# Low parts of eleven expert pages moved from POOL to VectorE, and four edits of order in the expert, attention and convolution stages

## The diff under test

Low parts: page (2, 1) and part 1 of units 4, 7, 10, 14, 17, 20, 24, 27, 30 and 34 go from POOL to VectorE, issued two units ahead at the end of VectorE's work for a unit; TensorE then waits for both parts. The page (0, 1) is split in two halves, as (0, 0) was. In neighbourhood attention a small exponential on ScalarE stands ahead of the loop. In differential attention the page split at pass 3 stands behind the last pass, and the factor lambda is folded into the scaling of the second map. In the convolution two modulation products come one page later.

```diff
@@ -223,10 +223,15 @@
             n = LANDED[u, part]
             return sem(f"expert_page_in_{n % SLOTS}"), 16 * (n // SLOTS + 1)
 
+        BY_VECTOR = [(2, 1)] + [(u, 1) for u in range(3, 36) if u not in MOD_UNITS]
+        BY_POOL = [(u, part) for u in range(2, NUNIT) for part in range(2) if (u, part) not in BY_VECTOR]
+
         def low_done(u, part):
             if (u, part) in EARLY:
                 return sem("expert_early_low"), EARLY.index((u, part)) + 1
-            return s_mlo, 2 * (u - 2) + part + 1
+            if (u, part) in BY_VECTOR:
+                return sem("expert_vector_low"), BY_VECTOR.index((u, part)) + 1
+            return s_mlo, BY_POOL.index((u, part)) + 1
 
         def low_parts(u, part):
             if u == NUNIT - 1 and part == 0:
@@ -673,6 +678,8 @@
                 .then_inc(sem("iota"), 1)
             for u in range(2, NUNIT):
                 for part in range(2):
+                    if (u, part) not in BY_POOL:
+                        continue
                     pool.wait_ge(s_mhi, 2 * u + part + 1)
                     if u < NUNIT - 1:
                         p_.tensor_tensor(PAIRL[u % 2][:, part].rearrange("p k n -> p (k n)"), expert_raw(u, part),
@@ -1124,7 +1131,8 @@
                 hi = PAIRH[u % 2].rearrange("p a (k n) -> p k a n", k=KD)
                 lo = PAIRL[u % 2].rearrange("p a k n -> p k a n")
                 if 0 in ks:
-                    pe.wait_ge(*low_done(u, 1))
+                    for part in range(2):
+                        pe.wait_ge(*low_done(u, part))
                     if u > 1:
                         pe.wait_ge(s_ghid, u - 1)
                     if u % NE8 == 0:
@@ -1146,14 +1154,16 @@
                 ps, x = PS[GATE_UP[u % 2]], (XGH[0], XGL[0])
                 if (u, part) == (0, 0):
                     pe.wait_ge(s_xl, 1)
-                    pe.wait_ge(sem("expert_first_half_low"), 1)
+                if u == 0:
+                    pe.wait_ge(sem("expert_first_half_low"), part + 1)
                 else:
                     pe.wait_ge(*low_done(u, part))
                 hi = PAIRH[u][:, part, :].rearrange("p (k n) -> p k n", k=KD)
                 lo = PAIRL[u][:, part]
                 for k in range(KD):
-                    if (u, part, k) == (0, 0, KD // 2):
-                        pe.wait_ge(s_xl, 2)
+                    if (u, k) == (0, KD // 2):
+                        if part == 0:
+                            pe.wait_ge(s_xl, 2)
                         pe.wait_ge(*low_done(u, part))
                     last = mm3x(ps[:, part * S:(part + 1) * S], [a[:, k, :] for a in x], [w[:, k, :] for w in (hi, lo)],
                                 k == 0, k == KD - 1)
@@ -1400,8 +1410,8 @@
                 mod_product(MOD_AT["cin"] - 1 + q)
             for q in range(4):
                 linear(PA["cin"] + 8 + q, opened(pe, "cb", q), Y)
-                if q < 2:
-                    mod_product(MOD_AT["cin"] + 3 + q)
+                if 1 <= q < 3:
+                    mod_product(MOD_AT["cin"] + 2 + q)
             for q in range(4):
                 ps = opened(pe, "cout", q)
                 if q == 0:
@@ -1620,13 +1630,16 @@
             routing_exp()
             act.wait_ge(s_page, PA["ctx_ff"])
             gathered_hi(0, 0)
-            act.wait_ge(*expert_in(0, 0))
-            for half in range(2):
-                cols = slice(half * PAGE // 2, (half + 1) * PAGE // 2)
-                f(PAIRH[0][:, 0, cols], expert_raw(0, 0)[:, cols], ACT.Copy)\
-                    .then_inc(s_mhi if half else sem("expert_first_half_high"), 1)
+            def split_halves(part):
+                act.wait_ge(*expert_in(0, part))
+                for half in range(2):
+                    cols = slice(half * PAGE // 2, (half + 1) * PAGE // 2)
+                    f(PAIRH[0][:, part, cols], expert_raw(0, part)[:, cols], ACT.Copy)\
+                        .then_inc(s_mhi if half else sem("expert_first_half_high"), 1)
+
+            split_halves(0)
             gathered_hi(0, 1)
-            expert_split(0, 1)
+            split_halves(1)
             expert_split(1, 0)
             expert_split(1, 1)
             for u in range(NUNIT):
@@ -1692,6 +1705,7 @@
                 after(PA["proj_a"] + q)
             after(VA_AT[0])
             queries(QA_AT[0])
+            f(ST[:, 24:25], EPSC[:, 0:1], ACT.Exp)
             for a in range(NA_N + 2):
                 if a < NA_N:
                     act.wait_ge(sem("mx2"), a + 1)
@@ -1735,10 +1749,9 @@
                     h, qb = b // TB, b % TB
                     f(PT2[:, h % 2, :, qb * P:(qb + 1) * P], ps[:, :].rearrange("p (a t) -> p a t", a=NKT), ACT.Copy)\
                         .then_inc(sem("pt3"), 1)
-                if a == 3:
-                    after(PA["proj_b"] + 5)
                 if a == DF_N:
                     sub_squares(0)
+                    after(PA["proj_b"] + 5)
             sub_root(0)
             sub_squares(1)
             sub_root(1)
@@ -2227,22 +2240,28 @@
                     v.tensor_tensor(OSL[:, half], PS[n][:, :], OSH[:, half].bitcast(f32), ALU.subtract).then_inc(s_osl, 1)
 
             gathered_lo(0, 0)
-            cols = slice(0, PAGE // 2)
-            dve.wait_ge(sem("expert_first_half_high"), 1)
-            v.tensor_tensor(PAIRL[0][:, 0, 0:KD // 2].rearrange("p k n -> p (k n)"), expert_raw(0, 0)[:, cols],
-                            PAIRH[0][:, 0, cols].bitcast(f32), ALU.subtract).then_inc(sem("expert_first_half_low"), 1)
-            cols = slice(PAGE // 2, PAGE)
-            dve.wait_ge(s_mhi, 1)
-            v.tensor_tensor(PAIRL[0][:, 0, KD // 2:KD].rearrange("p k n -> p (k n)"), expert_raw(0, 0)[:, cols],
-                            PAIRH[0][:, 0, cols].bitcast(f32), ALU.subtract).then_inc(sem("expert_early_low"), 1)
+            def low_halves(part):
+                for half in range(2):
+                    cols, ks = slice(half * PAGE // 2, (half + 1) * PAGE // 2), slice(half * KD // 2, (half + 1) * KD // 2)
+                    if half == 0:
+                        dve.wait_ge(sem("expert_first_half_high"), part + 1)
+                    else:
+                        dve.wait_ge(s_mhi, part + 1)
+                    v.tensor_tensor(PAIRL[0][:, part, ks].rearrange("p k n -> p (k n)"), expert_raw(0, part)[:, cols],
+                                    PAIRH[0][:, part, cols].bitcast(f32), ALU.subtract)\
+                        .then_inc(sem("expert_early_low") if half else sem("expert_first_half_low"), 1)
+
+            def expert_low(u, part):
+                dve.wait_ge(s_mhi, 2 * u + part + 1)
+                v.tensor_tensor(PAIRL[u % 2][:, part].rearrange("p k n -> p (k n)"), expert_raw(u, part),
+                                PAIRH[u % 2][:, part, :].bitcast(f32), ALU.subtract).then_inc(low_done(u, part)[0], 1)
+
+            low_halves(0)
             gathered_lo(0, 1)
+            low_halves(1)
             aux_copy(0)
-            for n, (u, part) in enumerate(EARLY):
-                if n == 0:
-                    continue
-                dve.wait_ge(s_mhi, n + 1)
-                v.tensor_tensor(PAIRL[u][:, part].rearrange("p k n -> p (k n)"), expert_raw(u, part),
-                                PAIRH[u][:, part, :].bitcast(f32), ALU.subtract).then_inc(sem("expert_early_low"), 1)
+            expert_low(1, 0)
+            expert_low(1, 1)
             for u in range(NUNIT):
                 j, e = u // NE8, u % NE8
                 dve.wait_ge(s_gsil, u + 1)
@@ -2273,6 +2292,8 @@
                         gathered_lo(j + 1, e - 5)
                     elif e == 7:
                         aux_copy(j + 1)
+                if (u + 2, 1) in BY_VECTOR:
+                    expert_low(u + 2, 1)
                 if u == NUNIT - 3:
                     norm_head(2)
                 if u == NUNIT - 2:
@@ -2374,9 +2395,8 @@
                 c = 4 * (a % 2)
                 dve.wait_ge(sem("exp3"), 2 * a + 2)
                 link(v.reciprocal(ST[:, c + 2:c + 4], ST[:, c + 2:c + 4]))
-                link(v.tensor_tensor(ST[:, c + 3:c + 4], ST[:, c + 3:c + 4], LAMT[:, 4:5], ALU.mult))
                 prob = PROBD[a % 3]
-                link(v.tensor_scalar(prob[:, 1, :], prob[:, 1, :], ST[:, c + 3:c + 4], None, ALU.mult))
+                link(v.tensor_scalar(prob[:, 1, :], prob[:, 1, :], ST[:, c + 3:c + 4], LAMT[:, 4:5], ALU.mult, ALU.mult))
                 v.scalar_tensor_tensor(out=prob[:, 0, :], in0=prob[:, 0, :], scalar=ST[:, c + 2:c + 3],
                                        in1=prob[:, 1, :], op0=ALU.mult, op1=ALU.subtract)\
                     .then_inc(sem("pn3"), 1)
```

## The program it belongs to

```python
SEQ, D_MODEL = 256, 1024            # one batch; 4 groups x 8 experts, D_EXPERT = 256, top 2 inside one group
def hierarchical_moe(h, w_rg, b_rg, w_re, b_re, w_gate, w_up, w_down):
    ...                             # group by argmax, top 2 experts in it, weights in combine
    for e in range(N_EXPERTS):
        hid = jax.nn.silu(t @ w_gate[e]) * (t @ w_up[e])
        out = out + combine[:, e:e + 1] * (hid @ w_down[e])

def diff_attend(q, k, v, lam):
    s = jnp.einsum('bqhmd,bkhmd->bhmqk', q * q.shape[-1] ** -0.5, k)
    p = jax.nn.softmax(s.astype(jnp.float32), axis=-1)
    pd = (p[:, :, 0] - lam * p[:, :, 1]).astype(v.dtype)
    return jnp.einsum('bhqk,bkhe->bqhe', pd, v)

def conv_mixer(xn, w_in, w_out, conv_w):
    bg, cg, h = jnp.split(xn @ w_in, 3, axis=-1)
    u = cg * h
    v = ...                         # 3 taps along the sequence, one weight per channel
    return (bg * v) @ w_out

def reference(x, c, positions, ...):
    x = first_block(...)            # rmsnorm, MLA attention + Fourier mix, gates, hierarchical_moe, final norm
    return second_block(x, ...)     # layer 0: FFN, neighbourhood + differential attention, FFN
                                    # layer 1: FFN, conv_mixer, FFN; modulation vectors c @ mod_w before each
```

## Baseline

| what | value |
|---|---|
| median of 3 runs | 2061.59 us (2060.14 to 2062.55) |
| the profiled execution's own time | 2055.02 us |
| its span | 2053.1 us |
| PE busy | 1962.2 us, 96% |
| POOL busy | 1379.0 us, 67% |
| VectorE (DVE) busy | 999.3 us, 49% |
| ScalarE (ACT) busy | 825.1 us, 40% |
| PE busy from 300 to 372 us of the span (experts) | 67.09 of 72.00 us |
| PE busy from 1175 to 1200 us (neighbourhood attention) | 22.32 of 25.00 us |

### Its profile

The page is one execution under the profiler, slowest core; times in us unless marked ns, Lnnn a source line. Parts: engine busy times, 40 slices in busy tenths (PEclk is TensorE's granted clock), DMA queues, the critical chain, the costliest instruction groups (busy, mean ns, idle before and its releaser), DMA issues.

```text
span 2053.1 us, 34393 instructions
## 1 busy us (share of the span) xinstructions
PE 1962.2 (96%) x13838; PEld 1764.4 (86%) x13838; DVE 999.3 (49%) x2150; ACT 825.1 (40%) x872; POOL 1379.0 (67%) x321
## 2 busy tenths in 40 slices
PE   6999899999999999999999998899999999999998
PEld 4879766667666799999999777799999999989998
DVE  6766454547564565455335445443344334644212
ACT  4343444444444453334333323343334334334332
POOL 5727178888889668777775313277767786867784
PEclk9999899999999999999999999999999999999999
DMA  8637289998998656666665312256665665655552
GB/s 354 226 125 270 102 347 364 359 362 354 367 377 317 231 200 249 241 226 228 238 235 200 143 42 83 86 214 233 234 237 213 239 238 211 246 199 191 185 184 83
DMA packets 67414, 473.92 MB, mean 231 GB/s; under 512 B 8064, under 2 KB 9184, under 8 KB 10208
## 3 DMA queue, kind: packets, MB, share of 16 engines
q1 hardware_dynamic: 65344, 466.82, 60.0%
q10 hardware_dynamic: 1952, 5.44, 0.7%
HBM read 471.18 MB, written 1.05 MB: 230 GB/s over the span
## 4 chain that ended last, share of the span: by engine, by line
PE 47%; issue 23%; POOL 20%; DMA 6%; DVE 2%; ACT 1%; SPq 0%; POOLq 0%; ACTq 0%; DVEq 0%
POOL W L627 15%; PE bank L696 11%; PE bank L698 11%; PE bank L697 11%; DMA raw<-in_pages 5%; PE bank L1180 3%; POOL YC L678 2%; PE bank L702 2%; PE bank L704 2%; PE bank L703 2%; POOL W L678 1%; PE bank L730 1%; ACT W L1597 1%; PE bank L721 1%; PE bank L1081 1%
## 5 line engine op out<-in xcount | busy, mean ns | idle before, releaser
L627 POOL TENSOR_TENSOR W<-raw,W 128x2048 fp32r<-128x2048 f32 x220 | 1013.8, 4613 | 529.9 <-ACT W L1475 529.9
L696 PE MATMUL bank<-YH,W 128*128 128x256 f32 x1936 | 552.0, 285 | 1.1 <-POOL W L627 0.8
L697 PE MATMUL bank<-YL,W 128*128 128x256 f32 x1936 | 548.4, 283 | 0.0
L698 PE MATMUL bank<-YH,W 128*128 128x256 f32 x1936 | 548.3, 283 | 0.0
L1475 ACT ACTIVATE W<-raw 128x2048 fp32r<-128x2048 f32 x220 | 420.1, 1909 | 305.2 <-PE bank L698 279.3
L696 PEld LDWEIGHTS bank<-YH,W 128*128 128x128 f32 x1936 | 371.7, 192 | 3.9 <-POOL W L627 1.2
L697 PEld LDWEIGHTS bank<-YL,W 128*128 128x128 f32 x1936 | 372.0, 192 | 0.4 <-issue 0.2
L698 PEld LDWEIGHTS bank<-YH,W 128*128 128x128 f32 x1936 | 371.9, 192 | 0.0
L1806 DVE SCALAR_TENSOR_TENSOR bank<-mraw,CA,bank 128x256 f32<-128x256 f32 x696 | 329.1, 489 | 20.3
L1903 DVE TENSOR_TENSOR bank<-bank,SIL 128x256 f32<-128x256 f32 x110 | 47.6, 432 | 545.8 <-ACT SIL L1494 545.8
L696 PE MATMUL bank<-HH,W 128*128 128x256 f32 x880 | 249.7, 284 | 0.5 <-DVE HL L1905 0.4
(11 more groups left out here) (351 smaller groups left out, 3128.9 us busy)
## 6 DMA issues: line engine op xcount, KB each, us to landing
raw<-in_pages SPq DMA_DIRECT2D x299, 1024.0 KB, 4.8
mraw<-in_mpages SPq DMA_DIRECT2D x98, 1024.0 KB, 6.9
R<-in_pages SPq DMA_DIRECT2D x24, 1024.0 KB, 5.7
XR<-in_pages SPq DMA_DIRECT2D x17, 1024.0 KB, 5.5
R<-in_mpages SPq DMA_DIRECT2D x4, 1024.0 KB, 16.3
HT<-in_acts ACTq DMA_DIRECT2D x1, 1024.0 KB, 14.1
CT<-in_mpages SPq DMA_DIRECT2D x1, 1024.0 KB, 19.4
raw<-in_mpages SPq DMA_DIRECT2D x1, 1024.0 KB, 25.2
```

The costliest lines, as they stand in the source:

```text
L627: nc.gpsimd.tensor_tensor(WL[:, p % SLOTS, :], raw[:, p % SLOTS, :], WH[:, p % SLOTS, :].bitcast(f32), ALU.subtract).then_inc(s_lo, 1)
L696: mm(out, w[0], x[0], start=start, stop=False, skip_group_check=True)
L697: mm(out, w[0], x[1], start=False, stop=False, skip_group_check=True)
L698: return mm(out, w[1], x[0], start=False, stop=stop, skip_group_check=True)
```

## Expected

TensorE was taken to set the time nearly everywhere, so gains are its waits: 4.5 (differential attention) + 2.1 (convolution) + 3 (experts) = 9.6 us; 2061.6 - 9.6 = 2052 us, range 2047 to 2058.

## Measured

The kernel needs nearly the same time, 0.45% less.

| | before | after |
|---|---|---|
| median of 6 runs | 2059.61 us (2057.77 to 2062.55) | 2049.31 us (2045.03 to 2050.93) |
| the profiled execution | 2055.02 us | 2048.99 us |
| its span | 2053.1 us | 2047.1 us |
| PE busy | 1962.2 us | 1959.7 us |
| POOL busy | 1379.0 us | 1329.3 us |

The ratio is 0.9955, 95% interval 0.9943 to 0.9966: 10.3 us faster by the medians, 7 to 12 us by the interval. The two profiled executions are 6.0 us apart, because that of before was 4.6 us under its own median. The traces therefore show the mechanisms, and the timed runs show the size.

A forecast was written before the change was run, and what follows sets the result against it.

The forecast's parts named there:

- Differential attention, forecast -4.5 us: Differential attention: moving the page split behind the last pass removes a stall of about 4.1 us; with the shorter chain, -4.5 us.
- Convolution, forecast -2.1 us: Convolution: the longest TensorE wait for modulation products, 2.1 us, goes when the product no longer stands behind other work.
- Experts, forecast -3 us: Expert stage: VectorE's faster low parts remove the 2.3 us wait at unit 2 and 0.7 us of other waits.
- The way to a slower kernel: Experts: POOL holds up VectorE's ten later pages by up to 4.6 us each; kernel takes 2070 us; chance of slower 0.05.
- Neighbourhood attention, forecast 0: Neighbourhood attention: ScalarE's 4.74 us idle before the first exponential awaits VectorE's maximum, so an earlier table load gives 0.

## Afterwards

### Why the prediction was right

Forecast was 2052 us (2047 to 2058), 9.6 us faster; measured 2049.31 us, 10.3 us faster, ratio 0.9955 (0.9943 to 0.9966). The direction and the size were right, but two of the four terms were mis-sized and made up for each other: the expert term was too large and the convolution's too small. That the sum came within 0.7 us is in part luck.

**The main cause.** The gain comes from two waits of TensorE, one in differential attention and one in the convolution, each with a stretch at half clock behind it. With only the page split moved out of the softmax passes the kernel was 4.5 us faster, with only the two modulation products moved 3.5 us. With the attention and convolution edits alone the kernel took 2050.17 us against 2058.65, ratio 0.9962 (0.9949 to 0.9975); with the expert edits alone 2056.28, ratio 0.9991 (0.9978 to 1.0004).

**Differential attention, forecast -4.5 us: right in mechanism and size, but the price was made up differently.** In the kernel before ScalarE split a weight page in the middle of the softmax passes, POOL made its low part for 4.67 us, and a VectorE operation between SBUF tiles that takes 0.75 us took 4.875 us, ending 0.56 us behind POOL's. With only that split moved behind the last pass the same line has a longest operation of 0.752 us and the kernel is 4.5 us faster (ratio 0.9978, 0.9961 to 0.9995), 3.7 us between the traces; all edits together give 4.2 us there. The prediction took the 4.1 us by which the operation was too long, and 0.4 us for the shorter chain. TensorE's own waits fell by less, from 7.3 to 5.2 us with the move alone and to 4.8 with all edits. The rest is clock: behind the stall TensorE ran at a granted clock of 0.50 for 3.4 us, which cost another 1.7, and at 1.00 in the same work without the stall. The Trainium skill, SBUF — State Buffer, section "SBUF: two separate sides", calls the port pair of VectorE and GpSimd an exclusive lock: whichever starts first holds it for the whole instruction and the other fully blocks. This case's trace agrees: 4.875 us beside POOL's 4.67, which had started 0.35 us before, and 0.75 without it.

**Convolution, forecast -2.1 us: the wait was right, the term was too small.** The prediction took the 2.1 us that TensorE waited for a modulation sum, and put nothing for the clock behind that wait. With the two products moved one page on the kernel was 3.5 us faster (ratio 0.9983, 0.9968 to 0.9998), and by the traces too; the interval alone would allow 2.1, the traces do not. Behind the wait the granted clock was 0.5 for 3.4 us, which did the work of 1.7 us; it stays at 1.00 once the wait is gone. 2.1 + 1.7 = 3.8 us is what the wait cost.

**Experts, forecast -3 us: this term failed.** The step was that the 2.3 us wait at unit 2, once removed, comes off the end. The wait did go: with the low part of page (2, 1), the second gate-and-up page of unit 2, made by VectorE, the silu of unit 2 comes 3.2 us sooner, about 1.7 us of it because a half-clock stretch behind the wait is gone too. But the lead did not last. The whole change is 1.4 us late at the last unit's silu, and counted without the stretches at half clock no expert stage of the four kernels with expert edits is more than 0.2 us shorter than before. The timed runs of the expert edits alone, between 4.5 us faster and 0.8 slower, do not exclude the forecast 3 us; the traces and the run with page (2, 1) alone on VectorE carry the finding. The ten later pages are not what loses the lead: with page (2, 1) alone on VectorE it was 0.9 us at unit 5 and gone at unit 13, and the kernel took 2060.72 us against 2057.24 (ratio 1.0011, 0.9993 to 1.0029). They gain nothing that shows either: with them but without page (2, 1) the ratio was 0.9998 (0.9983 to 1.0014). That the halves of page (0, 1) bring nothing, as forecast, is borne out: with them and page (2, 1) left on POOL, unit 2 was 0.7 us late.

Where the lead goes is seen in the waits of ScalarE and POOL from 262 to 680 us. Before (us in total, times, longest):

```profile
ACT W L1597 <- DMA raw<-in_pages: 136.1, 73, 5.2
...
POOL W L678 <- ACT W L1597: 70.8, 13, 49.0
...
POOL YC L678 <- ACT W L1597: 38.8, 14, 4.3
```

After:

```profile
ACT W L1607 <- DMA raw<-in_pages: 157.2, 75, 6.4
POOL W L685 <- ACT W L1607: 88.3, 13, 49.4
...
POOL YC L685 <- ACT W L1607: 72.0, 17, 7.6
```

ScalarE waits 21 us longer for pages, and POOL, with eleven operations fewer, only waits longer for ScalarE. The queues moved no more than they did. From 300 to 600 us, first before and then after:

```profile
300.00:600.00 300.00, 291.60 (x1257) 206.72 (x1256) 174.21 (x340) 131.53 (x123) 251.86 (x57) 1.00 0.91 359
```

```profile
300.00:600.00 300.00, 290.44 (x1248) 205.85 (x1247) 178.48 (x344) 129.78 (x123) 213.20 (x47) 0.99 0.91 356
```

The last number is GB/s: 359 and 356, at a DMA share of 0.91 in both. POOL worked 39 us less in these 300 us, and the pages came no sooner. The Trainium skill, SBUF — State Buffer, section "A bandwidth-pool intuition that's wrong", gives about 358 GB/s for HBM to one core. The means over 300 us lie there, but the traces do not show it as a limit: from 272.4 to 276.8 us the kernel before moved 413 GB/s, and in a stretch of 3.4 us of its convolution 405.

The queue that issues the pages waited as well, because a slot is loaded again only when its last reader is done. Its waits in the same 418 us, before and after:

```profile
SPq L595 <- PE bank L1180: 159.3, 38, 12.1
SPq L587 <- POOL YC L678: 97.3, 22, 7.6
SPq L587 <- POOL W L678: 87.6, 23, 6.6
```

```profile
SPq L600 <- PE bank L1190: 147.7, 38, 12.1
SPq L592 <- POOL YC L685: 101.2, 23, 7.8
SPq L592 <- POOL W L685: 95.4, 20, 7.3
```

Both sums are 344 us: the waits for TensorE's down products became 11.6 us shorter and those for POOL's low parts 11.7 us longer, although POOL had less to do. So the rate of the queues and the wait for slots are both candidates for what holds the stage.

How ScalarE then hands the late page on is seen at unit 3, in its timeline after the change:

```profile
292.20 1.92 ACT L1607 ACTIVATE W<-raw 128x2048 fp32r<-128x2048 f32 x1 [4.96 <-DMA raw<-in_pages]
295.91 1.92 ACT L1607 ACTIVATE W<-raw 128x2048 fp32r<-128x2048 f32 x1 [1.79 <-DMA raw<-in_pages]
297.73 0.36 ACT L1618 ACTIVATE WRT<-bank 128x256 f32<-128x256 f32 x1
```

The copy of the hidden block stands behind two splits that wait for their pages. It came at 297.73 us, though TensorE had turned the block from 293.93 us, and the down product waited 1.06 us for it. A unit that is early meets that wait, or the next late page. That late pages set the stage is read from these rows and argued, not shown: neither a kernel whose pages come faster nor one with a fourth slot was tried, and which of the two candidates holds the pages back stays open.

**The way to a slower kernel did not happen.** It was feared that VectorE's low parts stand behind POOL's, hold the hidden block and cost TensorE 1.5 us each. They do stand behind them. Three of VectorE's low parts after the change (L2256), and the operation that makes the hidden block (L2272):

```profile
266.35 4.29 DVE L2256 TENSOR_TENSOR W<-raw,W 128x2048 fp32r<-128x2048 f32 x1 [0.67 <-ACT W L1607]
...
286.73 4.29 DVE L2256 TENSOR_TENSOR W<-raw,W 128x2048 fp32r<-128x2048 f32 x1 [2.68 <-ACT W L1607]
290.94 0.47 DVE L2272 SCALAR_TENSOR_TENSOR MSK<-SIL,R,bank 128x256 f32<-128x256 f32 x1
...
396.89 2.29 DVE L2256 TENSOR_TENSOR W<-raw,W 128x2048 fp32r<-128x2048 f32 x1
```

Two took 4.29 us where a free one takes 2.29. The hold was thus 2.0 us and not the feared 4.6. The second kept the hidden block waiting until 290.94 us, but TensorE turned it only at 293.93: the slack in TensorE's order was larger than the hold.

**Neighbourhood attention, forecast 0: right.** ScalarE's first exponential still waits 4.53 us for VectorE's maximum, 4.74 before.

### What to carry to other kernels

Before work is moved off a busy engine, look at what that engine waits for: here POOL gave up 50 us of work and mostly waited longer for ScalarE, which waited longer for pages, and at full clock the expert stage became no shorter. Look instead for a single long operation of an engine that shares ports, placed inside a short chain of another: moving one page split out of the softmax passes was worth 4.5 us. Price a wait of TensorE with the granted clock behind it, not with the wait alone: in the convolution 2.1 us of waiting cost 3.5 us, and in attention 2.1 us of waiting less gave 3.7 us between the traces.

### What the runs showed of the hardware that was not expected

- A wait of 2.1 us on an otherwise full TensorE was followed by 3.4 us at a granted clock of 0.5 (1.2 of 2.4 GHz). At expert unit 2 the same followed a wait of 2.3 us: the clock was 0.61 on the mean from 272.4 to 276.8 us, and 1.00 in the same work without that wait. In differential attention a wait of 3.5 us was followed by 3.4 us at 0.50, and with the wait gone the clock there was 1.00.
- In neighbourhood attention the clock differs between executions with the same code there. From 1170 to 1190 us of the kernel before it was 0.91 on the mean:

```profile
1170.00:1190.00 20.00, 18.80 (x68) 8.97 (x69) 11.76 (x31) 7.84 (x19) 0.00 (x0) 0.91 0.16 54
```

In the profiled executions of the two kernels with only part of the expert edits it was 0.66 (first without the ten pages, then without page (2, 1)):

```profile
1175.00:1195.00 20.00, 18.95 (x52) 8.83 (x52) 9.16 (x22) 6.32 (x15) 0.32 (x1) 0.66 0.15 54
```

```profile
1175.00:1195.00 20.00, 18.74 (x52) 8.73 (x52) 9.37 (x22) 6.32 (x15) 0.54 (x1) 0.66 0.15 53
```

- Those executions took 2066.5 us, and the timed runs of one kernel in that set lie up to 18 us apart (2053.38 to 2071.67). What decides between the two courses there stays open.
